# Norms around the first expert mixture moved into its neighbouring stages, and three of four residual adds moved to GpSimd

### What is the reference?

```
x = x + g1 * mixer(modulate(x, norm_mix_g, sh1, sc1))
h = modulate(x, norm_ffn_g, sh2, sc2)            # rms_norm(x) * g * (1 + sc2) + sh2
x = x + g2 * moe(h)                              # top 2 of 16 experts per token
# layer 1 begins with modulate(x, norm_mix_g, ...) again
```

### What does the change do?

- **Norm in front.** The stage `modulated(modc[0], 1, ...)` is gone. In `project_even` ACT takes each tile's square root right behind its square, DVE scales tiles 0 and 1 (`scale_rows`) in the projection's loop and tiles 2 and 3 behind it, PE turns tile 0 inside the loop and tiles 1 to 3 after its last product, and ACT (`low_rows`) and DVE (`high_rows`) write `hT`.
- **Norm behind.** The stage `modulated(modc[1], 0, ...)` is gone as well. The tail of the expert stage runs in two written orders, `act_order` and `dve_order`. S is the scaling of a gathered tile, W the weighted sum and gate, N the reciprocal and scaled rows, Q square and root, A3 the add of tile 3 on DVE, L and H the low and high rows of `hT`.
- **Adds.** GpSimd adds tiles 0 to 2 to `x`, DVE only tile 3.
- **Buffers and signals.** The first two tiles are gathered into `spare` and no longer into `hT`. SP itself raises `ring_free`, once the rows of tiles 0 and 1 have landed. GpSimd waits for the last DVE and ACT instruction of the tail, does one 128x1 operation and drains, before it leaves the stage.

```diff
-                rows_of = hT[:, :, :].rearrange("p k t -> p (k t)") if i < 2 else \
+                rows_of = spare[:, :] if i < 2 else h_tok[:, :, :].rearrange("p m d -> p (m d)")
...
+            act_order = ["S0", "S1", "Q0", "S2", "S3", "Q1", "L0", "Q2", "L1", "Q3", "L2", "L3"]
+            dve_order = ["W0", "W1", "N0", "W2", "N1", "W3", "A3", "H0", "N2", "H1", "H2", "N3", "H3"]
...
+                    sp.wait_ge(yg_landed[1], p * 32 + 32)
+                    sp.sem_inc(pass_loaded, 1)
+                sp.sem_inc(ring_free.sem, 1)
...
+                    for i in range(nt):
+                        pe.wait_ge(tiles_made, p * N_DVE + dve_count[f"N{i}"])
+                        for k in range(KT):
+                            mm = pe.transpose(bank[2 * i + k // 4][:, (k % 4) * P:(k % 4 + 1) * P],
+                                              yg(i, 1)[:, k * P:(k + 1) * P], ident[:, :])
...
+                    for i, m in enumerate(tiles[:-1]):
+                        pool.wait_ge(tiles_made, p * N_DVE + dve_count[f"W{i}"])
+                        pool.tensor_tensor(x[:, m, :], yg(i, 0), x[:, m, :], ALU.add).then_inc(yg_added, 1)
+
+                    pool.wait_ge(tiles_made, p * N_DVE + N_DVE)
+                    pool.wait_ge(yg_scaled, p * N_ACT + N_ACT)
+                    pool.tensor_tensor(step[:, N_EXP + 1:], ones[:, 0:1], ones[:, 0:1], ALU.mult)
                     pool.drain()
-
-                pool.sem_inc(ring_free.sem, 1)
...
+                        elif what[0] == "Q":
+                            if i < nt - 1:
+                                act.wait_ge(yg_added, p * (nt - 1) + (i + 1))
+                            else:
+                                act.wait_ge(tiles_made, p * N_DVE + dve_count["A3"])
+                            square(act, tiles[i], yg(i, 1))
+                            act.drain()
...
+                        elif what[0] == "N":
+                            dve.wait_ge(yg_scaled, p * N_ACT + act_count[f"Q{i}"])
+                            dve.reciprocal(stats[:, 2, at:at + 1], stats[:, 1, at:at + 1])
+                            dve.drain()
+                            ins = dve.tensor_scalar(yg(i, 1), x[:, m, :], stats[:, 2, at:at + 1], None, ALU.mult)
...
+                def turn(m):
+
+                    pe.wait_ge(rows_scaled.sem, r0 + m + 1)
+                    pe.wait_ge(po_kept, pk0 + (6, 7, 7, 8)[m])
...
                 for half in range(2 * N_T):
+                    if half == 14:
+                        turn(0)
...
+                for m in range(1, 4):
+                    turn(m)
...
+                        if t in (5, 6):
+                            scale_rows(t - 5)
+                high_rows(0)
+                scale_rows(2)
+                high_rows(1)
+                scale_rows(3)
+                high_rows(2)
+                high_rows(3)
...
         if l:
-            modulated(modc[l], 0, list(range(4)))
             odd_mixer(gates)
...
-        modulated(modc[l], 1, tiles)
+        if l:
+            modulated(modc[l], 1, tiles)
```

More of the change, by code:

```diff
@@ L540, in moe @@
             entered = stage_done.n
-            buffers.append(two(sb(mem, f"spare{l}", [P, KT * COLS])))
+            spare = sb(mem, f"spare{l}", [P, KT * COLS])
+            buffers.append(two(spare))
             buffers.append(two(h_tok[:, :, :].rearrange("p m d -> p (m d)")))
@@ L2401, in _, with low_rows @@
                         mm.then_inc(po_full, 1)
+                for m in range(1, 4):
+                    turn(m)
             @st.scalar
             def _(act):
+                def low_rows(m):
+                    act.wait_ge(bank_full.sem, f0 + 2 * m + 1)
+                    for k in range(4):
+                        scale, shift = mods(m, k)
+                        ins = act.activation(hT[:, k, m * P:(m + 1) * P], bank[turn_banks[m][0]][:, k * P:(k + 1) * P],
+                                             ACT.Identity, scale=scale, bias=shift)
+                    if m == 0:
+                        ins.then_inc(bank_free_act.sem, 1)
                 load_root(act)
@@ L2413, in _, with scale_rows, high_rows @@
                         act.drain()
-                        square(act, m, junk[:, :])
+                        square(act, m, xn[:, m, :])
+                        act.drain()
+                        act.activation(stats[:, 1, NORM0 + m:NORM0 + m + 1], stats[:, 0, NORM0 + m:NORM0 + m + 1], ACT.Sqrt,
+                                       scale=1.0 / D, bias=eps_col[:, :]).then_inc(act_out.sem, 1)
+                    if half == 2 * N_T - 1:
+                        low_rows(0)
+                for m in range(1, 4):
+                    low_rows(m)
             @st.vector
             def _(dve):
+                def scale_rows(m):
+                    dve.wait_ge(act_out.sem, a0 + m + 1)
+                    dve.reciprocal(stats[:, 2, NORM0 + m:NORM0 + m + 1], stats[:, 1, NORM0 + m:NORM0 + m + 1])
+                    dve.drain()
+                    dve.tensor_scalar(xn[:, m, :], x[:, m, :], stats[:, 2, NORM0 + m:NORM0 + m + 1], None, ALU.mult)\
+                        .then_inc(rows_scaled.sem, 1)
+                def high_rows(m):
+                    dve.wait_ge(bank_full.sem, f0 + 2 * m + 2)
+                    for k in range(4, KT):
+                        scale, shift = mods(m, k)
+                        dve.tensor_scalar(hT[:, k, m * P:(m + 1) * P], bank[turn_banks[m][1]][:, (k - 4) * P:(k - 3) * P],
+                                          scale, shift, ALU.mult, ALU.add)
                 for half in range(2 * N_T):
```

103 lines of the change are left out of this document (76 added, 27 removed).

### What did one profiled run look like?

How to read it: one execution, slowest core, us unless ns; L and a number is a source line. 1 busy time by engine, 2 the same in 40 slices (tenths; PEclk the granted TensorE clock), 3 DMA queues, 4 the chain that set the end, 5 groups by cost and what they waited for, 6 DMA issues and landing times.

```text
span 2569.5 us, 29784 instructions
## 1 busy us (share of the span) xinstructions
PE 2385.6 (93%) x11632; PEld 1577.6 (61%) x11632; DVE 918.1 (36%) x2276; ACT 476.1 (19%) x1046; POOL 112.3 (4%) x180
## 2 busy tenths in 40 slices
PE   7999999699974886998799999999999999999999
PEld 3465543334322453333368888888875888888874
DVE  1256432411003553232227882223112688312320
ACT  2233321211113331111112121011101112201210
POOL 0000000000001001000000003000000000400000
PEclk8999999799997997998899999999999999999999
DMA  8403389589994626999544343444344443344433
GB/s 272 135 33 115 144 310 342 204 303 365 379 360 168 213 86 225 361 380 387 213 136 131 140 150 136 164 131 159 129 155 137 134 152 140 131 164 131 154 133 106
DMA packets 293243, 501.66 MB, mean 195 GB/s; under 512 B 22896, under 2 KB 115312, under 8 KB 293104
## 3 DMA queue, kind: packets, MB, share of 16 engines
q1 hardware_dynamic: 282336, 474.39, 52.7%
q0 software_dynamic: 4096, 14.16, 1.8%
q10 hardware_dynamic: 6672, 11.21, 1.2%
HBM read 489.63 MB, written 10.09 MB: 194 GB/s over the span
## 4 chain that ended last, share of the span: by engine, by line
PE 88%; DVE 4%; SPq 3%; DMA 3%; DVEq 1%; issue 1%; ACT 1%; ACTq 0%; POOL 0%; POOLq 0%
PE bank L3034 36%; PE bank L3020 5%; PE bank L696 4%; PE bank L1150 3%; PE bank L2003 3%; PE bank L1991 3%; PE bank L3145 3%; PE bank L3155 3%; PE bank L2398 2%; PE bank L2503 2%; PE bank L730 2%; PE bank L284 2%; PE bank L1181 2%; SPq L575 1%; SPq L1031 1%; PE bank L2561 1%
## 5 line engine op out<-in xcount | busy, mean ns | idle before, releaser
L3034 PE MATMUL bank<-hT,ring 128*128 128x256 f32 x3456 | 761.3, 381 | 6.0 <-DVE hT L3345 6.0
L3034 PEld LDWEIGHTS bank<-hT,ring 128*128 128x128 f32 x3456 | 653.9, 191 | 96.4 <-issue 9.4
L3466 DVE SCALAR_TENSOR_TENSOR y_conf<-y_glu,s_cw,y_conf 128x256 f32<-128x256 f32 x480 | 195.0, 478 | 0.8
L3564 DVE SCALAR_TENSOR_TENSOR y_conf<-bank,s_fw,y_conf 128x255 f32<-128x255 f32 (+1 forms) x176 | 72.7, 475 | 214.6 <-ACT y_conf L3288 212.9
L3020 PE MATMUL bank<-ring,hT 128*128 128x512 f32 (+1 forms) x320 | 121.6, 543 | 6.1 <-DVE hT L3345 6.1
L3020 PEld LDWEIGHTS bank<-ring,hT 128*128 128x128 f32 x320 | 57.5, 195 | 70.7 <-issue 69.0
L1991 PE MATMUL bank<-ring,hT 128*128 128x384 f32 (+1 forms) x224 | 88.9, 540 | 0.0
L2003 PE MATMUL bank<-ring,hT 128*128 128x384 f32 (+1 forms) x224 | 88.8, 539 | 0.0
L3288 ACT ACTIVATE y_conf<-bank,s_fb,s_fw 128x256 f32<-128x256 f32 x88 | 42.5, 563 | 192.5 <-PE bank L3034 192.5
L869 DVE TENSOR_TENSOR hidA<-sgT,bank 128x256 f32<-128x256 f32 x16 | 6.7, 421 | 197.8 <-ACT sgT L822 86.0
L3145 PE MATMUL bank<-y_gates,ring 128*128 128x256 f32 x352 | 76.1, 379 | 0.0
(11 more groups left out here) (584 smaller groups left out, 2959.1 us busy)
## 6 DMA issues: line engine op xcount, KB each, us to landing
extra<-in_exp_w SPq DMA_DIRECT2D x72, 1024.0 KB, 12.4
ring<-in_exp_w SPq DMA_DIRECT2D x72, 1024.0 KB, 13.9
ring<-in_ada_w SPq DMA_DIRECT2D x24, 2048.0 KB, 9.1
ring<-in_w_in SPq DMA_DIRECT2D x24, 2048.0 KB, 7.6
ring<-in_w_up SPq DMA_DIRECT2D x44, 1024.0 KB, 6.5
ring<-in_w_in SPq DMA_DIRECT2D x32, 1024.0 KB, 7.7
spare<-in_exp_w SPq DMA_DIRECT2D x24, 1024.0 KB, 12.9
h_tok<-in_exp_w SPq DMA_DIRECT2D x18, 1024.0 KB, 12.6
```

The source lines that it names most:

```text
L3034: mm = pe.matmul(b, w[:, k, j * P:(j + 1) * P], moving(k), start=(k == 0), stop=(k == KT - 1))
L3466: ins = dve.scalar_tensor_tensor(conf[:, f, :], src, cw[:, f, k:k + 1], conf[:, f, :], ALU.mult, ALU.add)
L3564: ins = dve.scalar_tensor_tensor(a, b[j // 2][:, lo:lo + S_LAT - sh], cw[:, t, k:k + 1], a, ALU.mult, ALU.add)
```

### How long did it take before?

| | |
|---|---|
| median of 3 runs | 2572.15 us (2571.84 to 2574.32) |
| the profiled execution | 2571.44 us |
| its span in the trace | 2569.5 us |
| PE, DVE, ACT, POOL busy | 93%, 36%, 19%, 4% of the span |
| last product of `project_even` to router product | 445.3 to 458.46 us |
| last expert product to first product of `odd_mixer` | 774.1 to 812.33 us |

### What did the forecast say?

TensorE ended last in 88% of the chain, so only stretches where PE waits could move. Head -1.0, tail +4.2 and clock +2.3 gave +5.5; with 2571.4 and 0.7 that is 2577.6 us, range 2567 to 2581.

### What happened to the run time?

New time over old: 1.0025, so close to no change.

The changed kernel takes **2579.66 us** in the median of 7 runs (2578.6 to 2581.83), the kernel before on the same chip 2571.84; the ratio is 1.0025, 95% interval 1.0016 to 1.0034. So it is slower, by 6.4 us with 4 to 9 as the interval (the ratio compares the runs of the two kernels; the plain medians lie 7.8 apart). 2577.6 had been forecast. The profiled execution took 2579.66 too, with a span of 2577.5 (before 2569.5): the two traces differ by 8.0 us.

What follows compares the result with a forecast made beforehand.

Steps and rivals of the forecast that it cites:

- Case A: Whole kernel: the forecast's own sum, +5.5 us, own range 2574 to 2581; chance 0.40.
- GpSimd's add: Expert stage's tail: one 128x1024 add on GpSimd takes 2.35 us, between 1.9 and 2.54.
- The port's hold: Tail: DVE and GpSimd run one instruction at a time, the later waiting; DVE's sums and scaled rows are held.
- The tail's schedule: Tail: operations laid out in order; PE starts odd_mixer 32.1 us behind the first landing instead of 27.9, +4.2.
- GpSimd leaving last: End of the expert stage: GpSimd's wait, 128x1 operation, drain and end of loop behind H3 cost 1.0 us.
- The clock at odd_mixer's start: odd_mixer's first dense products run slower after PE's idle stretches in the tail: +2.3 us, from 0 to 3.4.
- The head: Norm ahead of the router: router starts 2.8 us earlier, lower clock costs 1.8; net -1.0, between -3.6 and -0.5.
- case B: Head: PE's clock stays up, -3.6 there and +6.5 elsewhere, +2.9 in all, 2575 us; chance 0.16.
- Ring loads against the gathers: Tail: ring loads start earlier, while rows of tiles 2 and 3 still come; taken to cost nothing.
- rival E: Tail: ring loads starve the gathers; landing 3 us late gives +8.5, 2580.6 us; chance 0.14.
- Rival C: Tail: no hold by the port, PE starts at 27.3; +0.7 in all, 2573 us; chance 0.16.
- Rival D: Tail closes up, DVE never waits, PE starts at 22.4; -6.5 with the head, 2565.7 us; chance 0.14.

### Why was the prediction right?

The forecast was 2577.6, +5.5 by its own execution; measured were +5.4 to +6.4 from the ratios (0.0021 and 0.0025 of 2574 and 2572). Case A came. The terms at their measured sizes (-0.4 for the head up to the last expert product, +4.3, +1.6 to +2.0) sum to 5.5 to 5.9, so the terms that were named carry the result. That the total comes so close is in part luck: the head's term and the end of the stage were each about 0.5 too low, the rest of the schedule 0.4 and the clock's term 0.3 to 0.7 too high. Point by point:

- **GpSimd's add**, 2.35 forecast, 2.34 measured.
- **The port's hold**, right, and for the scaled rows too, which no row of before showed. The three stretched operations of a trace (2.4 to 3.3 for W1's sum, 2.8 for N0 and N1) stand in all traces with three adds on GpSimd, one in that with one add, none in those without. The sentence that 3 x 1.2 come back as 3 x 2.35 is too much: an add holds the operation that begins beside it only for what is left of the add, 1.3 to 2.1 here, 5.4 in all. Its schedule had this right.
- **The tail's schedule**: PE 32.1 behind the landing by the sum, 32.2 in three traces. It included the wait of H3 for tile 3's turn.
- **GpSimd leaving last**, 1.0 in the sum, 1.45 measured, where DVE leaves last in 0.10. Mis-sized by 0.4; since the total is right to 0.1, the rest of the schedule was that much too long.
- **The clock at odd_mixer's start**, +2.3 forecast (0 to 3.4); 1.6 to 2.0 in the three traces (43.27, 43.17 and 42.87 against 41.30), and gone where idle PE was filled. The premise that odd_mixer began at full clock before held in two traces with the old tail (41.30 each) and not in the third (43.00, the kernel before filled at the first expert). With the new tail and nothing filled it was slow in each of the four traces whose adds are on GpSimd, so the change makes the slow start the usual one; what it costs on average so few traces don't tell.
- **The head**, -1.0 forecast. From the first product of `project_even` to the first expert product, 136.1 and 136.4 with the old head became 134.7 to 135.3 in the nine traces with the new head and nothing filled there: -0.8 to -1.7. Seven of the nine went the way described: the router product began 2.85 earlier behind the projection's first product (2.8 forecast), took 3.43 to 3.64, and the stretch from it to the first expert product was 1.5 to 2.0 longer (1.8 forecast). In the other two the router product took 1.92, but the projection's first product had taken 5.40 instead of 3.70. That was not quite case B either: the clock fell at tile 2's turn and was back for the router product. What the forecast had wrong here is that a shift at the head goes through to the end. Up to the last expert product the stretch is 412.3 to 413.5 (412.8 in the mean of the nine) against 413.1 to 413.4 with the old head: about -0.4 is left. What takes the rest was not tried.
- **Ring loads against the gathers**, taken at nothing. They start 4 us behind the landing, and the last rows land 9.3 behind it instead of 8.6. That lies under N0's hold (to 11.5), so it costs nothing, and **rival E** (gathers starved) did not come.
- **Rival C** (no hold, PE at 27.3) describes the kernel with all adds on DVE by accident: 27.6. **Rival D** failed by its own sign: the tail had DVE operations of 2.5 to 2.8 beside the adds, and PE started at 32.2 and not 22.4. Without hold and without GpSimd at the end the tail is 26.2, but there all four adds are DVE's again.
- **Not in the forecast**: +1.4 ahead of the first product of `project_even`, in code that the change leaves alone. This start lies between 355.0 and 359.6 in all traces; it is scatter, and with the +0.5 of the last stretch so are about 2 of the 8.0 us between the two profiles.

### What carries over to other kernels?

Before a DVE operation moves to GpSimd to balance them, look for a row in which both run on SBUF operands: if DVE stands still for what is left of GpSimd's instruction, the move costs up to 2.1 where it saves 1.23, and the one add that was moved alone made PE start 0.7 later. Look as well at what the engine will wait for once the operation is gone: here that was another 3.0. Let GpSimd leave a stage before the others do, if another engine's wait can vouch for its work. Where PE idles in pieces, read the clock over a longer stretch, not at one product: here a clock loss avoided at one place came back at the next idle piece, and a filling that is too long costs more than the clock.

### What was not expected of the hardware?

- DVE's scaled rows, one SBUF tensor and a scalar per partition, were held by GpSimd's add as the two-tensor sums were: 0.75 to 2.8. The Trainium skill, "GPSIMD Engine Reference", section 1, states such contention for operations of DVE in a 2-port mode. The stretched rows agree if the scaled rows run in that mode, which no run here shows by itself.
- The same idle piece of PE (2.25 to 2.28, ahead of the second expert's first product) left the product behind it at 3.65 in all traces in which the first expert product was slow (5.8 to 6.6), and made it 5.3 in the three in which filling ahead of that one brought it to 3.65. Likewise router product and first projection product: one or the other was slow in each of the nine. What ties them together was not tried.
- The small end of a stage on GpSimd, a 128x1 operation of 0.19, cost 1.45 from its release to PE's start.
